# An encoder block on eight cores: q's weight stream ahead of kv, one ring slot at a time lent to the state-space mixer, scores and probabilities earlier

## The edit

The order of the steps is rewritten from kv to the end of b1, and the ring with it.

- All four pairs of q0 now stand ahead of kv. The blocks g0 to g3 move up by four pairs against tab, past, bu and the rest.
- scores and exps stand ahead of the second half of fix0, and probs ahead of scan1. y1 moves behind b1.
- The slots that leave the ring go one at a time, each after a certain load has been placed: after load 0 its slot 0, after load 8 its slot 8 (kv's first unit), after load 17 its slot 2. Load 16 goes into the slot of load 1, load 17 into that of load 2.
- own0 moves to slot 8, v_t to slot 0, gate_t to slot 2. prods moves to the part of xg that holds the 64 tokens before the core's own, which only kv reads.
- c_pad is loaded from ScalarE's queue after all pasts, and slot 18 comes in at load 51 without it, slots 8 and 16 at 64, 17 at 68, 0 at 75, 2 at 90. turn g2 no longer waits for the pasts.

```diff
-ORDER = ["kv", "tab0", "q0:0-1", "past0", "tab1", "q0:1-2", "past1", "tab2", "q0:2-3", "past2", "tab3", "q0:3-4", "past3",
+ORDER = ["q0:0-4", "kv", "tab0", "g0:0-1", "turn q0", "past0", "tab1", "g0:1-2", "past1", "tab2", "g0:2-3", "past2", "tab3",
...
-LENT = (0, 1, 2)
+LENT = (0, 8, 17)
...
-for _step, _ring, _slots in (("g2:1-2", 13, (18,)), ("b1:0-1", 14, (2, 16)), ("b1:1-2", 16, (17,)), ("a1:0-1", 17, (0,)),
-                             ("turn o0", 18, (1,))):
+for _step, _ring, _slots in (("scores", 13, (18,)), ("l0:0-1", 14, (8, 16)), ("l0:1-2", 16, (17,)), ("a1:0-1", 17, (0,)),
+                             ("turn o0", 18, (2,))):
...
-    if _u == FIRST:
-        for _p in LENT:
-            _last.pop(_p)
...
+    if _u in LENT:
+        _last.pop(_p)
...
-        own = [at("own0", [P, L, MO, 2 * HP], 16), at("own1", [P, L, MO, 2 * HP], 144.5)]
-        prods = at("prods", [P, GT, 2 * QT, 2, GC], 0)
-        v_t = [at(f"v_t{i}", [P, GT, 2, P], kb) for i, kb in enumerate((4, 12))]
-        gate_t = at("gate_t", [P, 2 * KT, TOK], 8)
+        own = [at("own0", [P, L, MO, 2 * HP], 64), at("own1", [P, L, MO, 2 * HP], 144.5)]
+        prods = at("prods", [P, GT, 2 * QT, 2, GC], 182.5)
+        v_t = [at(f"v_t{i}", [P, GT, 2, P], kb) for i, kb in enumerate((0, 4))]
+        gate_t = at("gate_t", [P, 2 * KT, TOK], 16)
...
-                    sp.dma_start(c_pad[:, :, :, :], c_p).then_inc(c_here, 16)
-                elif u >= FIRST and p in (2, 16):
+                elif u >= FIRST and p in (8, 16):
...
                     sp.wait_ge(units_done, last_unit("g3"))
+                    sp.wait_ge(past_ready, HT)
...
+                elif step == "past7":
+
+                    act.wait_ge(past_done, HT)
+                    act.dma_start(c_pad[:, :, :, :], c_p).then_inc(c_here, 16)
...
-                        if n == 2:
-
-                            act.wait_ge(past_done, HT)
```

More of the change, by code:

```diff
@@ L368, in load @@
                     sp.wait_ge(ya_ready, 1)
-                elif u >= FIRST and p == 1:
+                elif u >= FIRST and p == 2:
                     sp.wait_ge(mrg_ready, 2)
```

## What the kernel has to compute

```python
h = rms_norm(x, norm1_g)                     # x: 512 x 2048
proj = h @ w_in
u, q, k, v, ga, gb = split(proj)             # 1024, 1024, 128, 128, 2048, 2048 columns
y_a = s5_mixer(u, lam, log_dt, b, c, d_skip, w_glu, b_glu)
y_b = sink_window_attention(q, k, v, sinks)  # 16 heads, blocks of 64 queries by 128 keys
merged = sigmoid(ga) * (y_a @ w_a) + sigmoid(gb) * (y_b @ w_b)
x = x + merged @ w_o
h2 = rms_norm(x, norm2_g)
x = x + (silu(h2 @ w_gate) * (h2 @ w_up)) @ w_down
return rms_norm(x, normf_g)
```

## The kernel as it stood

| what | value |
|---|---|
| median of 3 runs | 757.46 us (754.99 to 757.82) |
| the profiled execution | 762.36 us |
| its span, slowest core (core 5) | 760.6 us |
| spans of the 8 cores | 753.0 to 760.6 us |
| busy: PE, PEld, DVE, ACT, POOL | 78%, 35%, 26%, 14%, 3% of the span |
| moved by DMA | 236.62 MB, mean 311 GB/s |
| chain that ended last | DMA 58%, PE 27%, DVE 12% |

### One profiled run, no edit

The page is one execution under the profiler, slowest core; times in us unless marked ns, Lnnn a source line. Parts: engine busy times, 40 slices in busy tenths (PEclk is TensorE's granted clock), DMA queues, the critical chain, the costliest instruction groups (busy, mean ns, idle before and its releaser), DMA issues.

```text
span 760.6 us, 7261 instructions; the slowest of 8 cores (753.0 to 760.6 us)
## 1 busy us (share of the span) xinstructions
PE 593.4 (78%) x2999; PEld 269.9 (35%) x2999; DVE 199.9 (26%) x415; ACT 107.5 (14%) x191; POOL 21.4 (3%) x35
## 2 busy tenths in 40 slices
PE   8999999999159986676675777778877877567765
PEld 6888875344024422222221222222222222222222
DVE  3997425999963211000100000000000000000002
ACT  5544442341020100000100000000000000000001
POOL 0000020320100000000000000000000000000000
PEclk9999999999669999999989897787777779998899
DMA  7999948999939999999999999999999999999991
GB/s 213 282 287 341 334 144 280 312 336 333 341 142 319 325 337 339 340 338 337 332 339 339 336 336 335 337 331 339 343 338 339 333 338 339 337 332 338 340 315 49
DMA packets 45328, 236.62 MB, mean 311 GB/s; under 512 B 6480, under 2 KB 15824, under 8 KB 18544
## 3 DMA queue, kind: packets, MB, share of 16 engines
q1 hardware_dynamic: 44368, 234.90, 92.8%
q0 software_dynamic: 208, 0.59, 0.4%
q10 hardware_dynamic: 720, 0.68, 0.3%
HBM read 235.56 MB, written 0.52 MB: 310 GB/s over the span
## 4 chain that ended last, share of the span: by engine, by line
DMA 58%; PE 27%; DVE 12%; issue 1%; SPq 1%; ACT 0%; DVEq 0%
DMA ring<-w_U 31%; DMA ring<-w_d 17%; PE acc L982 12%; PE side L918 5%; DMA ring<-w_o 5%; DMA ring<-w_a 4%; PE turn L918 3%; PE acc L918 3%; DVE tmp L146 2%; DVE own L149 1%; DMA w_raw<-w_u 1%; DVE own L147 1%; PE side L1120 1%; DVE power L330 1%; DVE past L738 1%
## 5 line engine op out<-in xcount | busy, mean ns | idle before, releaser
L982 PE MATMUL acc<-ring,xg 128*64 128x512 f32 x1024 | 274.1, 684 | 69.7 <-DMA ring<-w_U 69.7
L982 PEld LDWEIGHTS acc<-ring,xg 128*64 128x64 f32 x1024 | 85.9, 154 | 236.9 <-issue 235.2
L982 PE MATMUL acc<-ring,m_t 128*64 128x512 f32 x352 | 91.1, 666 | 37.8 <-DMA ring<-w_d 36.3
L886 DVE SCALAR_TENSOR_TENSOR s_c<-s_b,turn 128x256 f32<-128x256 f32 x11 | 4.6, 421 | 245.3 <-ACT s_b L607 245.3
L982 PEld LDWEIGHTS acc<-ring,m_t 128*64 128x64 f32 x352 | 30.6, 152 | 97.0 <-issue 95.3
L982 PE MATMUL acc<-ring,mrg 128*64 128x512 f32 x128 | 32.3, 650 | 15.2 <-DMA ring<-w_o 13.7
L891 DVE TENSOR_TENSOR x<-x,turn 128x512 f32<-128x512 f32 x2 | 1.4, 688 | 128.1 <-PE turn L1141 128.1
L531 ACT ACTIVATE g_sb<-acc,col 128x512 f32<-128x512 f32 x11 | 7.6, 687 | 180.9 <-PE acc L982 179.3
L531 ACT ACTIVATE g_sb<-acc 128x512 f32<-128x512 f32 x9 | 5.4, 595 | 194.0 <-PE acc L982 194.0
L658 DVE TENSOR_TENSOR w_low<-w_raw,wk_hi 128x1024 fp32r<-128x1024 f32 x16 | 19.6, 1225 | 19.2 <-ACT wk_hi L482 17.3
L982 PEld LDWEIGHTS acc<-ring,mrg 128*64 128x64 f32 x128 | 10.7, 148 | 35.4 <-issue 33.7
(11 more groups left out here) (203 smaller groups left out, 525.6 us busy)
## 6 DMA issues: line engine op xcount, KB each, us to landing
ring<-w_G SPq DMA_DIRECT2D x44, 1024.0 KB, 34.4
ring<-w_U SPq DMA_DIRECT2D x44, 1024.0 KB, 34.4
ring<-w_d SPq DMA_DIRECT2D x42, 1024.0 KB, 34.0
ring<-w_g SPq DMA_DIRECT2D x32, 1024.0 KB, 10.9
ring<-w_o SPq DMA_DIRECT2D x16, 1024.0 KB, 34.7
ring<-w_q SPq DMA_DIRECT2D x8, 1024.0 KB, 25.5
ring<-w_b SPq DMA_DIRECT2D x8, 1024.0 KB, 17.5
ring<-w_a SPq DMA_DIRECT2D x8, 1024.0 KB, 23.1
```

The costliest lines, as they stand in the source:

```text
L982: ins = mm(acc[nb % 2][rows, :], still[job[0]][:, k, :], k_tiles(ring[PLACE[u]], NB)[:, j, :], start=k == 0, stop=k == kt - 1)
```

## A guess before measuring

The weight stream at 337 GB/s with two dry stretches was taken to bound the kernel. Core 4's 758.3 - 19.7 + 2.5 = 741.1, 19.5 less than 760.6, gave 738.0 us from the 757.46 median; range 733 to 748.

## Measured

Run time went down by 2.9%.

The changed kernel takes a median of 734.60 us (734.06 to 736.85, four runs); the kernel before took 757.64 us beside it (754.99 to 758.16, four runs). The ratio is 0.9708, with a 95% interval from 0.9678 to 0.9739: faster by 23.0 us. On the chip that ran the second copy of after and the first runs with four and with eight loads in flight, cores 6 and 7 often ended some 10 us behind the others, which makes the intervals there wide.

What follows compares the result with a forecast made beforehand.

Steps and rivals of the forecast that it cites:

- What bounds the kernel: The weight stream at 337 GB/s and two stretches where its queue runs dry, 23.9 us lost on core 5.
- First dip: Weight queue dry over 100 to 120 us; q0 ahead of kv leaves 2.5 of 13.0 us, bounds 0 and 6.
- rival 2: At 100 to 120 us, single releases don't keep the queue full: 6 us stay, not 2.5; 741.5 us; chance 0.08.
- Second dip: Queue dry over 215 to 230 us as TensorE waits for prob; early scores and probs take 10.9 us to 0.
- the sum: Core 4's span falls from 758.3 to 741.1 and counts as slowest: 19.5 us less than core 5's 760.6, giving 738.0.
- Which core counts: At the kernel's end, core 4 (19.7 us lost in dips) is slowest after the change, 741.1 against core 5's 739.2.
- the pair's mean: Alternative for cores 4 and 5 sharing a memory: their mean loss, 21.8 us, counts; 20.5 us less, 737.0 us.
- VectorE next: VectorE's chain to y1 ends at 249.4; 5.8 us to spare before load 66; cost 0, bound 5.
- the bad case: At l0's first pair: y1 takes twice as long and the pair 5.66 us, leaving 0.8 us to spare.
- Rival 1: VectorE's chain to y1 grows by a tenth; the queue stands 4 to 9 us: 742 to 747 us; chance 0.20.
- c_pad: On ScalarE's queue it lands near 217, wanted by y0 at 222: no cost; rival of lateness, slower, chance 0.03.
- Paid for in full: Along the weight stream, whatever a stretch moves below 337 GB/s is lost; later slices can't make it good.

Runs made afterwards that it cites:

- second copy of after: The changed kernel, unchanged, run again beside the runs with four and eight loads in flight: 739.97 us, ratio 0.9735.
- the first runs with four and with eight loads in flight: Changed kernel, but from load 100 on SP waits for a load's fourth or eighth predecessor to land: 731.81 us (0.9677) and 740.19 us (0.9751).
- the run with slot 6: Changed kernel, but slot 6 leaves the ring first instead of slot 0, so q0's first pair frees two loads: 730.62 us, ratio 0.9699.
- the experiment with late scores: Changed kernel with VectorE's old order put back (fix0's second half and scan1 before scores, join1 and entry1 before probs): 741.85 us, ratio 0.9779.
- the first copy: The changed kernel, unchanged, run again as the measure for other runs on the same chip: 733.33 us, ratio 0.971.
- the delays: Changed kernel with 7 or 14 unused VectorE reductions ahead of fix1's second half (8.7 or 17.4 us): 732.65 us (0.9657) and 741.31 us (0.9826).
- the 14 reductions: Changed kernel with 14 unused reductions over score on VectorE ahead of fix1's second half, 17.4 us: 741.31 us, ratio 0.9826.
- the 7 reductions: Changed kernel with 7 unused reductions over score on VectorE ahead of fix1's second half, 8.7 us: 732.65 us, ratio 0.9657.

## Looking back

### Why the prediction came out as it did

- **What bounds the kernel: held, with a limit.** 22.2 of the 27.2 us by which the mean span fell lie between 100 and 290, and each dip came back with its half of the order. The limit is the second copy of after: where the clock is 0.81, TensorE is busy all through and two cores fall to 289 and 296 GB/s.
- **First dip, 2.5 us left of 13.0: mis-sized.** On core 5 it is 20 x (1 - 279/337) = 3.4, in the mean of all cores, against 341, 4.4. The release came earlier than assumed (on core 3 q0 starts at 97.99, not 99.16), and the queue also ran dry earlier, near 100 us and not at 102.4. In the mean of the cores 2.6 us are lost over 100 to 104, where 2.1 were forecast for the dry start, and 1.8 over 104 to 120, where 0.4 were: there the term took the full rate, and the mean of the cores is at 254 to 282 GB/s over 106 to 110. This is the small form of rival 2 in size, but want of loads, its reason, doesn't explain it, as the run with slot 6 shows. 279 GB/s on core 5 is under the 290 that was named as the mark.
- **Second dip, 10.9 to 0: held.** 337 GB/s on core 5, and the experiment with late scores brings back the wait (21.01 us) and ten dry us behind it, from 234 on. power1 came at 144.4 for 145.9, the scores at 200.2 for 201.3, the transposes of prob at 212.3 for 212.5, the wait 5.17 for 4.4.
- **What was not counted: the stretches behind the dips.** "Two dips" left out that the ring lives from hand to mouth behind each: over 120 to 200 and 230 to 290, 4.0 and 2.8 us were short before, and 0.6 and 0.6 are now. On the mean of the cores the two dips gave 16.8 us (22.0 less 5.2), not the 19.5 of the sum, and the stretches behind them 5.6: 22.4 together, beside 23.0 by the medians. So the forecast came within 3.4 us in part by luck, as two misses offset each other.
- **Which core counts: open.** Core 4's smaller loss was taken for the sum, 19.7; the mean of all cores over both dips was 22.0 (12.2 + 9.8). In the profiled execution core 4 did end 2.2 us behind core 5 (729.0 and 726.8), as the sum on own rows had it (1.9), but in the first copy they are 6.7 apart (729.5 and 722.8), so one execution says little. The slowest core of that execution was another one, core 3. The Trainium skill (HBM Reference, Specifications (TRN2)) says that the two cores of a domain share its bandwidth; the estimate from the pair's mean was 737.0, and no run here tells the two apart.
- **VectorE next: held, its slack near by luck.** fix1's first half ended at 238.2 for 238.6 and y1 at 248.6 for 249.4; the wait in front of y1 was 6.42 for some 10. TensorE's pair behind zz took 6.67 us, more than the 5.66 that the forecast set as the bad case, at no cost. With it the pair ended at 259.8 and not at 257.6, which by the forecast's own working leaves 3.6 us (263.4 less 259.8) of the 5.8; the delays measured 5.2 and 5.6. So 5.8 was near, but not by its working. Rival 1 did not happen; the 14 reductions show what it looks like.
- **c_pad: no cost.** It landed 11.4 us after its issue, at 206.3, where 217 was allowed for and y0 wants it at 222.8. The Trainium skill (DMA: Bandwidth & Descriptors, Queues, rings and completion order) says that a DMA engine goes round its queue rows packet by packet, from which the forecast estimated some 6 us; the row lies between that and the 21.4 of twice bias.
- **"Paid for in full": held for this change, not as a rule.** Before and after lose 16.8 and 16.1 at the end. But where 4.2 us were lost with the 7 reductions, the last 40 us lacked 3.0 less, so that later slices can have some room; the kernel before, with two dips, found none.

### What to carry to other kernels

Where a stream of weights sets the time, write a ledger: bytes over the full rate, and what each stretch lacks of it. It closes by construction and names no cause, but it shows the dips, and also the thin stretches behind them, which an average hides and which grow when TensorE's clock falls. A dip is closed by the order of what releases the buffers: move work that frees slots ahead of work that frees none, and test each half of such a change alone, since each closed its own dip here. A wait that moves to an engine with a few us to spare costs the stream what goes beyond them; delay it by two sizes on purpose and the slack is read off. An order that keeps the ring ahead at a full clock has to be looked at on cores with a low one too: at 0.81 the changed kernel had no room left.

### What the runs showed that was not expected

- The end of the stream drains slowly (302, 310, 240 and 82 GB/s in four windows of 4 us), in the kernel before as well. With the two delays near 260 us it lost 3.0 and 3.6 us less; why is open.
- Four loads of 1 MB in flight are enough for 336 to 342 GB/s; the wait from issue to landing falls from 34 to 12.4 us and the end loses 2.4 to 2.9 us less.
- The full rate is a matter of the execution: 337 to 338 GB/s over 300 to 700 us in one and 341 to 342 in another of the kernel before.
- At a granted clock of 0.81 over 120 to 200 us TensorE was busy all through and the changed kernel moved 289 and 296 GB/s, against 338 to 342 on the other cores of that execution.
- c_pad took 11.4 us on ScalarE's queue beside a full weight queue, and 17.3 in the weight queue.
